# Mixture-of-experts loop: experts dealt over four weight slots, blocks computed in pairs, filled rows alone moved

**Profiler page.** How to read it: one execution, slowest core, us unless ns; L and a number is a source line. 1 busy time by engine, 2 the same in 40 slices (tenths; PEclk the granted TensorE clock), 3 DMA queues, 4 the chain that set the end, 5 groups by cost and what they waited for, 6 DMA issues and landing times.

```text
span 2306.6 us, 30729 instructions
## 1 busy us (share of the span) xinstructions
PE 1895.5 (82%) x11496; PEld 1073.2 (47%) x11496; DVE 618.4 (27%) x1370; ACT 368.0 (16%) x767; POOL 138.4 (6%) x200
## 2 busy tenths in 40 slices
PE   2899987989888888887887389968888888888883
PEld 1544474655544444444444255545644444444441
DVE  1100165534411111111121530255511111111214
ACT  2110133443100000000000231235200000000001
POOL 0000000000000000000000400000010000000002
PEclk7999998988999899889899799979889998999996
DMA  7947103816289999999999822200589999999995
GB/s 277 386 160 268 54 35 110 297 42 246 91 356 419 419 419 419 420 419 419 420 418 420 310 110 73 73 1 1 237 343 420 418 419 420 418 420 419 419 419 195
DMA packets 171811, 670.72 MB, mean 291 GB/s; under 512 B 18202, under 2 KB 18916, under 8 KB 133988
## 3 DMA queue, kind: packets, MB, share of 16 engines
q1 hardware_dynamic: 127060, 551.33, 59.4%
q0 software_dynamic: 21632, 80.75, 9.1%
q10 hardware_dynamic: 23056, 37.77, 4.4%
HBM read 608.97 MB, written 60.82 MB: 290 GB/s over the span
## 4 chain that ended last, share of the span: by engine, by line
PE 54%; DMA 32%; DVE 5%; ACT 3%; SPq 3%; issue 2%; POOL 1%; ACTq 0%; DVEq 0%; POOLq 0%
DMA wreg<-in_w_exp_down 26%; PE bank L803 14%; PE bank L386 7%; PE bank L392 6%; PE bank L819 5%; PE bank L694 4%; PE bank L359 3%; PE bank L718 2%; DMA qkreg<-in_w_exp_down 2%; PE bank L811 2%; DMA vreg<-in_w_exp_down 1%; SPq L930 1%; PE bank L793 1%; SPq L862 1%; PE bank L791 1%
## 5 line engine op out<-in xcount | busy, mean ns | idle before, releaser
L803 PE MATMUL bank<-wreg,hreg 128*64 128x256 f32 x2304 | 334.1, 441 | 110.5 <-DMA wreg<-in_w_exp_down 108.6
L803 PEld LDWEIGHTS bank<-wreg,hreg 128*64 128x64 f32 x2304 | 176.9, 156 | 239.4 <-issue 168.9
L803 PE MATMUL bank<-qkreg,hreg 128*64 128x256 f32 x1152 | 163.9, 434 | 65.3 <-DMA qkreg<-in_w_exp_down 65.1
L1219 ACT ACTIVATE tmp<-bank 128x128 f32<-128x128 f32 x144 | 40.0, 278 | 899.7 <-PE bank L803 899.7
L1690 DVE COPY tmp<-bank 128x128 f32<-128x128 f32 x144 | 42.0, 292 | 499.2 <-PE bank L811 499.2
L803 PE MATMUL bank<-vreg,hreg 128*64 128x256 f32 x1152 | 148.0, 401 | 21.9 <-DMA vreg<-in_w_exp_down 21.9
L386 PE MATMUL bank<-hreg,wreg 128*128 128x512 f32 (+2 forms) x416 | 159.8, 543 | 0.0
L392 PE MATMUL bank<-wreg,hreg 128*128 128x512 f32 (+1 forms) x384 | 157.2, 570 | 2.7 <-ACT hreg L1003 2.7
L803 PEld LDWEIGHTS bank<-qkreg,hreg 128*64 128x64 f32 x1152 | 85.2, 152 | 141.6 <-DMA qkreg<-in_w_exp_down 94.8
L1695 DVE COPY tmp<-bank 128x512 f32<-128x512 f32 x144 | 99.6, 692 | 163.9 <-PE bank L819 163.9
L819 PE MATMUL bank<-wreg,tmp 128*64 128x512 f32 x576 | 135.8, 592 | 0.0
(11 more groups left out here) (255 smaller groups left out, 2024.4 us busy)
## 6 DMA issues: line engine op xcount, KB each, us to landing
wreg<-in_w_exp_gate SPq DMA_DIRECT2D x72, 1024.0 KB, 12.6
wreg<-in_w_exp_up SPq DMA_DIRECT2D x72, 1024.0 KB, 15.1
wreg<-in_w_exp_down SPq DMA_DIRECT2D x72, 1024.0 KB, 18.5
wreg<-in_w_mod SPq DMA_DIRECT2D x18, 2048.0 KB, 8.6
qkreg<-in_w_exp_gate SPq DMA_DIRECT2D x36, 1024.0 KB, 13.2
qkreg<-in_w_exp_up SPq DMA_DIRECT2D x36, 1024.0 KB, 15.3
qkreg<-in_w_exp_down SPq DMA_DIRECT2D x36, 1024.0 KB, 18.7
vreg<-in_w_exp_gate SPq DMA_DIRECT2D x36, 1024.0 KB, 11.9
```

Source lines behind the costliest of these rows:

```text
L803: last = mm(bank[2 + j % 2][m * SLOTS:(m + 1) * SLOTS, 0:2 * P].rearrange("p (a n) -> p a n", a=2), xT[:, k, :], w[:, :, k, m * P:(m + 1) ...
```

**Timings so far.**

| | before |
|---|---|
| three runs, us | 2308.26, 2308.4, 2309.75 |
| span of the profiled execution, us (its device time is not listed apart) | 2306.6 |
| TensorE matmul busy | 1895.5 us, 82% |
| VectorE, ScalarE, GpSimd busy | 618.4, 368.0, 138.4 us |
| DMA, mean over the span | 670.72 MB, 291 GB/s |
| chain that ended last | PE 54%, DMA 32%, DVE 5%, ACT 3%, SPq 3% |
| one expert's gate, up, down load | 1024.0 KB each, 12.6 to 18.7 us from issue to landing |

**Computes.**

```python
D_MODEL, SEQ, CTX_LEN, DEPTH = 1024, 256, 256, 2
N_EXPERTS, TOP_K, N_GROUPS, TOPK_GROUPS, D_EXPERT, MOE_BLOCK = 64, 6, 8, 4, 256, 128
...
def moe_ffn(t, w_router, router_bias, w_eg, w_eu, w_ed, w_sg, w_su, w_sd):
    '''DeepSeek-V3 style MoE on flat tokens t (N, D): sigmoid scores, group-limited top-k on score + bias,
    normalised selected scores times ROUTED_SCALE, SwiGLU experts, plus one shared SwiGLU expert.'''
    n_tok, d = t.shape
    scores = jax.nn.sigmoid(t.astype(jnp.float32) @ w_router.astype(jnp.float32))
    sel = scores + router_bias.astype(jnp.float32)
    grp = sel.reshape(n_tok, N_GROUPS, N_EXPERTS // N_GROUPS)
    grp_score = lax.top_k(grp, 2)[0].sum(-1)
    _, g_idx = lax.top_k(grp_score, TOPK_GROUPS)
    g_mask = jax.nn.one_hot(g_idx, N_GROUPS, dtype=jnp.float32).sum(-2) > 0
    e_mask = jnp.repeat(g_mask, N_EXPERTS // N_GROUPS, axis=-1)
    _, e_idx = lax.top_k(jnp.where(e_mask, sel, -jnp.inf), TOP_K)
    w = jnp.take_along_axis(scores, e_idx, axis=-1)
    w = w / jnp.sum(w, axis=-1, keepdims=True) * ROUTED_SCALE

    n_pairs = n_tok * TOP_K
    flat_e = e_idx.reshape(-1)
    flat_tok = jnp.repeat(jnp.arange(n_tok, dtype=jnp.int32), TOP_K)
    order = jnp.argsort(flat_e, stable=True)
    s_e, s_tok, s_w = flat_e[order], flat_tok[order], w.reshape(-1)[order]
    counts = jnp.bincount(flat_e, length=N_EXPERTS)
    padded = (counts + MOE_BLOCK - 1) // MOE_BLOCK * MOE_BLOCK
    p_end = jnp.cumsum(padded)
    p_start = p_end - padded
    c_start = jnp.cumsum(counts) - counts
    dest = p_start[s_e] + jnp.arange(n_pairs, dtype=jnp.int32) - c_start[s_e]
    n_blocks = (n_pairs + N_EXPERTS * (MOE_BLOCK - 1) + MOE_BLOCK - 1) // MOE_BLOCK
    n_rows = n_blocks * MOE_BLOCK
    row_tok = jnp.full((n_rows,), n_tok, jnp.int32).at[dest].set(s_tok)
    row_w = jnp.zeros((n_rows,), jnp.float32).at[dest].set(s_w)
    block_e = jnp.minimum(jnp.searchsorted(p_end, jnp.arange(n_blocks) * MOE_BLOCK, side='right'),
                          N_EXPERTS - 1).astype(jnp.int32)
    t_pad = jnp.concatenate([t, jnp.zeros((1, d), t.dtype)], axis=0)

    def block_ffn(args):
        b, e = args
        rows = lax.dynamic_slice(row_tok, (b * MOE_BLOCK,), (MOE_BLOCK,))
        xb = t_pad[rows]
        hb = jax.nn.silu(xb @ w_eg[e]) * (xb @ w_eu[e])
        return hb @ w_ed[e]

    y = lax.map(block_ffn, (jnp.arange(n_blocks, dtype=jnp.int32), block_e)).reshape(n_rows, d)
    routed = jax.ops.segment_sum(y * row_w[:, None].astype(y.dtype), row_tok,
                                 num_segments=n_tok + 1)[:n_tok]
    shared = (jax.nn.silu(t @ w_sg) * (t @ w_su)) @ w_sd
    return shared + routed
```

**Change tried.** Expert e always uses slot e % 4. A slot's stream is its 16 experts in order, each repeated for its further blocks, and a round takes one block from each of the four streams; the number of rounds is 16 plus the most further blocks in any stream. Where a slot's next block has the same expert, its loads carry a false condition. Slots 0 and 1, and 2 and 3, form pairs: one pair's gate and up fill two column groups with 512 moving columns, then come the transposes for the next pair, the turn of hidden, and down. Gate and up weights are loaded again as soon as the pair's gate and up are done, down weights after its down. Index lists name row 8192 for empty rows, which the bounds check skips; output rows are scattered to 6 x token + choice, so that SyncE reads them back with plain transfers of three rows per partition. The zero fill of the former output area is gone.

```diff
+def most_rounds(tokens):
+    return NE // NSLOT + tokens * TOPK // SLOTS
+AHEAD = 3
+SKIP = 64
+NOWHERE = 8192.0
...
+    same = (t % NSLOT == j % NSLOT)[:, 0:NE]
+    c["before"] = (same & (t < j)[:, 0:NE]).astype(f)
+    c["upto"] = (same & (t <= j)[:, 0:NE]).astype(f)
+    c["stream"] = (t % NSLOT == np.arange(NSLOT)[None, :]).astype(f)
+    c["turn1"] = (t // NSLOT + 1).astype(f)
+    at = np.arange(NSLOT * most_rounds(TOK))[None, :]
+    c["grid"] = np.where(t % NSLOT == at % NSLOT, at // NSLOT, -1).astype(f)
...
-        yb = [tmp[:, i * 512:(i + 1) * 512] for i in range(NSLOT)]
-        silub, hidb, hidTb = ([tmp[:, at + i * P:at + (i + 1) * P] for i in range(2)] for at in (2048, 2304, 2560))
-        NBACK = 8
-        backb = [(vreg if i < 4 else qkreg)[:, (2 + i % 4) * D:(3 + i % 4) * D] for i in range(NBACK)]
+        yb = [tmp[:, i * D:(i + 1) * D] for i in range(2)]
+        silub, hidb, hidTb = (tmp[:, at:at + 2 * P] for at in (2048, 2304, 2560))
+        NBACK = 3
+        backb = [vreg[:, 0:3 * D], vreg[:, 3 * D:6 * D], qkreg[:, 3 * D:6 * D]]
...
+                done(mm(b[:, 0:NE], xcol.to_broadcast([NE, P]), const("before", NE), start=True, stop=True), ("xs", l))
...
+                done(mm(b[0:NE, 0:1], const("upto", NE), xcol, start=True, stop=True), ("xe", l))
...
+                done(mm(b[0:1, 0:NSLOT], xcol, const("stream", NE), start=True, stop=True), ("nx", l))
...
+                def gate_up(q, h, g):
+                    for i in range(2):
+                        pe.wait_ge(sem(f"gate_up_loaded{l}_{2 * h + i}"), (g + 1) * 32)
+                    ge(pe, sem(f"xT_copied{l}"), q + 1)
+                    w = [slot[2 * h + i][:, 0:4096].rearrange("p (a k n) -> p a k n", a=2, k=KO) for i in range(2)]
+                    xT = xTb[h].rearrange("p (k s) -> p k s", k=KO)
+                    for k in range(KO):
+                        for i in range(2):
+                            last = mm(bank[2 + h][i * SLOTS:(i + 1) * SLOTS, :].rearrange("p (a n) -> p a n", a=2),
+                                      xT[:, k, i * SLOTS:(i + 1) * SLOTS], w[i][:, :, k, :], start=(k == 0), stop=(k == KO - 1))
+                    last.then_inc(sem(f"gate_up{l}"), 1)
+                def hidden_T(q):
+                    ge(pe, sem(f"hidden{l}"), q + 1)
+                    for m in range(2):
+                        last = mm(bank[4][:, m * P:(m + 1) * P], hidb[:, m * P:(m + 1) * P], ident, start=True, stop=True)
+                    last.then_inc(sem(f"hidT{l}"), 1)
+                def down(q, h, g):
+                    for i in range(2):
+                        pe.wait_ge(sem(f"down_loaded{l}_{2 * h + i}"), (g + 1) * 16)
+                    ge(pe, sem(f"hidT_copied{l}"), q + 1)
+                    ge(pe, sem(f"y0_out{l}"), q)
+                    ge(pe, sem(f"y1_out{l}"), q)
+                    w = [slot[2 * h + i][:, 4096:6144].rearrange("p (m n) -> p m n", m=2) for i in range(2)]
                     for m in range(2):
                         for half in range(2):
...
+                            for i in range(2):
+                                last = mm(bank[6 + half][i * SLOTS:(i + 1) * SLOTS, :],
+                                          hidTb[:, m * P + i * SLOTS:m * P + (i + 1) * SLOTS],
+                                          w[i][:, m, half * 512:(half + 1) * 512], start=(m == 0), stop=(m == 1))
                     last.then_inc(sem(f"down{l}"), 1)
...
+                def round_of(g):
+                    for h in range(2):
+                        q = g * 2 + h
+                        gate_up(q, h, g)
+                        tokens_T(q + 1, (h + 1) % 2)
+                        hidden_T(q)
+                        down(q, h, g)
                 tokens_T(0, 0)
...
+                round_of(0)
                 with pe.Fori(1, ng) as g:
...
+                    round_of(g)
...
+            def rows_back(l):
+
+                sp.wait_ge(sem(f"all_stored{l}"), 1)
+                for c in range(nt_of(l) * 2):
+                    if c >= NBACK:
+                        sp.wait_ge(sem(f"added{l}"), (c - NBACK + 1) * 3)
+                    t, half = c // 2, c % 2
+                    sp.dma_start(backb[c % NBACK],
+                                 yd[l][t * P * TOPK:(t + 1) * P * TOPK, :].rearrange("(p k) d -> p (k d)", k=TOPK)
+                                 [:, half * 3 * D:(half + 1) * 3 * D]).then_inc(sem(f"back{l}_{c % NBACK}"), 16)
...
+                def gates(e, j, cond=None):
                     for at, w in ((0, w_exp_gate), (2048, w_exp_up)):
...
+                        sp.dma_start(slot[j][:, at:at + 2048], w[l, bass.ds(e, 1)].rearrange("o (p k) n -> p (o k n)", k=KO), cond=cond)\
+                            .then_inc(sem(f"gate_up_loaded{l}_{j}"), 16)
+                def downs(e, j, cond=None):
+                    sp.dma_start(slot[j][:, 4096:6144].rearrange("p (m n) -> p m n", m=2),
+                                 w_exp_down[l, bass.ds(e, 1)].rearrange("o (m p) n -> p (o m) n", m=2), cond=cond)\
+                        .then_inc(sem(f"down_loaded{l}_{j}"), 16)
                 product(sp, ("m", l, 1, nt - 1))
...
+                gates(0, 0)
+                downs(0, 0)
                 sp.wait_ge(sem(f"h2_{l}"), nt)
...
+                for j in (2, 3):
+                    gates(j, j)
+                    downs(j, j)
                 product(sp, ("sd", l, nt - 1, 1))
...
+                gates(1, 1)
+                downs(1, 1)
                 sp.wait_ge(sem(f"routed{l}"), 1)
...
+                ng = sp.value_load(ngt[0:1, 0:1], min_val=0, max_val=most_rounds(nt * P) - NE // NSLOT) + NE // NSLOT
+                with sp.Fori(1, ng) as g:
+                    for h in range(2):
+                        e = [sp.value_load(tab[0:1, bass.ds(g * NSLOT + 2 * h + i, 1)], min_val=0, max_val=2 * SKIP - 1)
+                             for i in range(2)]
+                        sp.wait_ge(sem(f"gate_up{l}"), g * 2 + h - 1)
+                        for i in range(2):
+                            gates(e[i] % SKIP, 2 * h + i, e[i] < SKIP)
+                        sp.wait_ge(sem(f"down{l}"), g * 2 + h - 1)
+                        for i in range(2):
+                            downs(e[i] % SKIP, 2 * h + i, e[i] < SKIP)
                 ng_before = ng
...
+                    ge(act, sem(f"gate_up{l}"), q - 1)
+                    A(xTb[par][:, 0:512], bank[0][:, :], ACT.Copy)
+                    A(xTb[par][:, 512:1024], bank[1][:, :], ACT.Copy).then_inc(sem(f"xT_copied{l}"), 1)
+                def gate(q, h):
+                    ge(act, sem(f"gate_up{l}"), q + 1)
+                    ge(act, sem(f"hidden{l}"), q)
+                    A(silub, bank[2 + h][:, 0:2 * P], ACT.Silu).then_inc(sem(f"gated{l}"), 1)
+                def y_out(q, h, g):
+                    ge(act, sem(f"down{l}"), q + 1)
+                    ge(act, sem(f"y_stored{l}_{h}"), g * 16)
+                    A(yb[h][:, 0:512], bank[6][:, :], ACT.Copy).then_inc(sem(f"y0_out{l}"), 1)
+                def round_of(g):
+                    for h in range(2):
+                        q = g * 2 + h
+                        gate(q, h)
+                        copy_T(q + 1, (h + 1) % 2)
+                        y_out(q, h, g)
                 copy_T(0, 0)
...
+                round_of(0)
                 with act.Fori(1, ng) as g:
...
+                    round_of(g)
...
+                TT(kept, past[:, NSLOT:nb], past[:, 0:nb - NSLOT], ALU.is_equal)
+                link(STT(named.rearrange("p (g j) -> p g j", j=NSLOT), past.rearrange("p (g j) -> p g j", j=NSLOT), float(NSLOT),
+                         row[0:1, 0:NSLOT].unsqueeze(1).to_broadcast([1, nr, NSLOT]), ALU.mult, ALU.add))
+                STT(tab[:, NSLOT:nb], kept, float(SKIP), named[:, NSLOT:nb], ALU.mult, ALU.add)
...
+                    Lh, Hh = onehots(t, npr)
+                    for k in range(TOPK):
+                        i = t * TOPK + k
+                        TS(Lh[:, k, :], row[:, :], lo[:, i:i + 1], None, ALU.is_equal)
+                        last = TS(Hh[:, k, :], row[:, 0:npr], q6[:, i:i + 1], const("pair1")[:, i:i + 1], ALU.is_equal, ALU.mult)
+                    last.then_inc(sem(f"onehots{l}"), 1)
...
+                hole, rows = rsc[:, 512:512 + npr], rsc[:, 640:640 + npr]
+                link(TS(hole, b[:, 0:npr], 0.0, NOWHERE, ALU.is_equal, ALU.mult))
+                release(STT(rows, b[:, 0:npr], -1.0, hole, ALU.add, ALU.add), key)
                 taken(dve, key)
+                V.tensor_copy(dst[:, 0:min(npr, 2 * nr)], rows[:, 0:min(npr, 2 * nr)])
+                link(TS(hole, rows, 1.0 / TOPK, -(TOPK - 1) / (2.0 * TOPK), ALU.mult, ALU.add))
+                link(TS(hole, hole, ROUND, None, ALU.add))
+                link(TS(hole, hole, -ROUND, None, ALU.add))
+                link(V.tensor_copy(idx[:, 0:npr], hole))
...
+                def hidden(q, h):
+                    ge(dve, sem(f"gated{l}"), q + 1)
```

(101 more changed lines are left out.)

193 lines of the change are left out of this document (47 added, 146 removed).

**Outcome.** Run time went down by 5.4%.

The changed kernel takes 2185.11 us, median of four runs (2183.86 to 2187.17), against 2309.07 us before (2308.26 to 2311.82). The ratio is 0.9461, 95% interval [0.9448, 0.9474]: 5.4% or 124 us faster. The profiled execution's span is 2182.0 us, 124.6 less than the 2306.6 of before.

The account below looks back on a forecast made before the run. DMA traffic was taken to bound the expert loops, TensorE next. Some 50 us off the first loop and 55 off the second gave 2308 - 105 = about 2205 us, 8 times in 10 between 2150 and 2265.

Parts of the forecast that it names:

- That DMA bounds the loops and TensorE comes next: Both expert loops: weight and row traffic sets the pace at 419 GB/s; TensorE, busy 83.52 of 100 us, comes next.
- the removed traffic: Expert loops: 16 of 144 expert loads (50 MB) and empty rows (39 MB) go, some 89 MB or 212 us DMA time.
- the rule of two gathers for each group and two more: Old loops: 40 and 38 gathers, two per group of four blocks plus two, mean 19 and 17 groups.
- The total: Whole kernel: 2308 - 105 = about 2205 us, 8 times in 10 between 2150 and 2265.
- The first loop: First layer's expert loop: 42 pairs at 14.3 us, some held to 15.9 by loads, 610 us, 50 less than before.
- The number of rounds: Expert loops: 16 plus the worst slot's extra blocks, expected 21 in the first layer and 17 or 18 in the second.
- TensorE's price of a pair: Expert loops: a pair of blocks costs TensorE 14.0 us, taken as 14.3 us with an exposed copy before down.
- The waits for weights: First loop: of 42 pairs at 14.3 us, some are held to 15.9 us by loads.
- The second loop: Second layer's expert loop: loads and rows take 480 us, with imperfect overlap 500 to 510, some 55 less than before.
- The strongest way to the other side: Expert loops: experts over 64 rows share one slot, 25 and 19 rounds, 15 us a pair, about 2360 us; slower 0.06.
- The plain reload of the rows: Reading rows back plainly in place of 36 indirect gathers saves perhaps nothing to 5 us.

**Why the prediction was right, and where its steps missed.**

**The main cause, stated outright.** The kernel is 124 us faster because the expert loops move some 90 MB less: 50.3 MB of weights that a slot already held and 40 MB of empty rows. Before, those loops ran at a full DMA share, 410 and 406 GB/s on average and 419 in the middle. With both put back in the changed kernel it took 2320.78 us, 136 more than its 2185.11 and 11 more than the kernel before. Weights alone put back cost 81 us, empty rows alone 49. Everything else in the change (pairs, 512 columns, order, new index work, no zero fill) is together worth minus 11 us at the traffic of before: in the profiled executions the two loops are then 7.9 us shorter than before (655.4 and 586.9 us against 662.3 and 587.9), and the stretches outside them 24.3 us longer. No run takes the traffic out of the kernel before, so what its single blocks would have gained from that is not shown.

**That DMA bounds the loops and TensorE comes next** was right. The prediction put the removed traffic at 89 MB and 212 us of DMA time and held that only part of it would show. Of it 136 us do in the changed kernel. The rest fits TensorE taking over: 17 of 37 distances between one pair of blocks and the next in the first loop are below 13.2 us, where TensorE's own time for a pair is 13.08, and with the weights reloaded only 5 are. The groups of before, 19 and 17, were counted right, but the rule of two gathers for each group and two more gives 36 for 17 groups, not 38: two of the 38 instructions are stores of normalised rows.

**The total** was forecast at 2205 us within 2150 to 2265 and came at 2185. That it came so near is in part luck, for terms of the sum were off both ways. The first loop was forecast at 610 us and took 569.1: the number of rounds makes 57 us less, the price of a pair 46 less, the waits for weights 63 more. In front of the loops another 20 us had no term.

- *The number of rounds.* The step "16 plus the worst slot's extra blocks. I expect 21 in the first layer and 17 or 18 in the second" missed in the first layer. There are 19 and 17, read from GpSimd's gathers, two per round and three ahead. Two rounds too many, four pairs at 14.3 us, are 57 us. An uneven deal was possible; these inputs do not show one.
- *TensorE's price of a pair.* Forecast 14.3 us, 14.0 and an exposed copy of 0.3; measured 13.08. The 14.0 is a sum of durations, and in the rows that it was added up from an operation starts before the one ahead of it has ended. The same two blocks took 13.59 us from start to start before, of which TensorE was busy 13.29. The changed kernel is busy 12.41 us and waits 0.67 for the copy. So 0.7 us of the error are in the adding up, 0.9 us of work really went, and 0.4 came back with the longer wait. Start to start, gate and up went from 7.32 to 7.00 us, down from 3.69 to 3.45, the turn of hidden from 0.84 to 0.61, the transposes from 1.44 to 1.35. It is not the 512 columns: with 256 in the same stretch a pair still took 13.1 us. What fits is that TensorE changes between 64-wide and 128-wide tiles twice for a pair, not six times; an estimate from these numbers is 0.2 us a change. That was argued from the order of instructions, and no run here shows it by itself. The Trainium skill (TensorEngine Tiling (Array Packing), Key Properties) says that changing the tiling mode drains TensorE.
- *The waits for weights.* The step "42 pairs at 14.3 us, some held to 15.9 by loads" put them at 9 us over the 601 of TensorE's price. Measured, 38 pairs at 13.08 us are 497 us, and the loop took 72 more. TensorE sat idle for 47 us of it in front of gate and up, and was busy 496.3 us where 38 times 12.41 are 471.6, at a granted clock of 0.95 over the loop. Loaded rounds and light ones do not average: where a round loads its experts, its first pair takes about 20 us, and a round without loads cannot fall below TensorE's 13.08 us a pair. The 15.9 us is besides the load of a pair with the second layer's filled rows; the first layer's 3072 rows over 42 pairs give 16.4.
- *A later start.* No term stood for the index work in front of the loops. VectorE writes one-hot tables 128 wide for worst-case rounds where they had been 58 wide, in 48 instructions for four tiles instead of 12: from 602.75 to 609.8 us before, from 603.49 to 615.2 after. The last expert load ahead of the first loop is issued at 623.79 us, before at 618.46. Then the first pair needs both of its experts, where one block had started with one, and TensorE waits 6.68 us for them. The first loop starts 11.2 us later. The stretch between the loops is 8.5 us longer: the last expert load there comes 3.4 us later, and behind it TensorE waits 8.77 us for the first pair's gathered rows, before 4.12. That is 20 us in all.

Two blocks before and a pair after, busy us of PE, PEld, DVE, ACT, POOL with instructions, then granted clock, DMA share, GB/s:

```profile
909.00:922.59 13.59, 13.29 (x95) 7.29 (x93) 3.23 (x7) 1.16 (x3) 1.14 (x2) 1.00 1.02 417
```

```profile
1176.88:1189.96 13.08, 12.41 (x63) 5.80 (x61) 1.54 (x3) 2.06 (x4) 2.41 (x4) 1.00 0.43 158
```

VectorE in front of the first loop, one tile of four before, and then the first two of six choices of a tile after; last the first gate and up of the changed kernel:

```profile
602.75 0.96 DVE L1659 TENSOR_TENSOR hreg<-cst,tmp 128x768 f32<-128x768 f32 x1
603.62 0.52 DVE L1661 TENSOR_TENSOR tmp<-cst,tmp 128x348 f32<-128x348 f32 x1
604.17 0.40 DVE L1663 TENSOR_SCALAR tmp<-tmp,cst 128x348 f32<-128x348 f32 x1
```

```profile
603.49 0.29 DVE L1689 TENSOR_SCALAR hreg<-cst,tmp 128x128 f32<-128x128 f32 x1
603.69 0.34 DVE L1690 TENSOR_SCALAR hreg<-cst,tmp 128x128 f32<-128x128 f32 x1
603.94 0.28 DVE L1689 TENSOR_SCALAR hreg<-cst,tmp 128x128 f32<-128x128 f32 x1
604.14 0.34 DVE L1690 TENSOR_SCALAR hreg<-cst,tmp 128x128 f32<-128x128 f32 x1
```

```profile
633.57 8.88 PE L825 MATMUL bank<-wreg,hreg 128*64 128x512 f32 x32 [6.68 <-DMA wreg<-in_w_exp_up]
```

A tile took 1.74 us before (602.75 to the next at 604.49) and takes six times 0.45 us after, 2.7.

**The second loop** was right in kind: DMA holds it in nearly all rounds, 32 to 34 us for four experts and their rows. It was forecast to gain 55 us and gained 49.7, but two errors cancel in that. It was to take 500 to 510 us and took 538.2. Its bytes were right (373 GB/s over 538.2 us are 200.7 MB, 201.4 were reckoned), and the loss by imperfect overlap was not 20 to 30 us over 480 but 58. The loop before was reckoned at 555 to 565, that is 595 less the 30 us of the four experts loaded ahead, and took 587.9; in the first layer, reckoned at 660 before and measured at 662.3, the sum left these 30 us in.

**The strongest way to the other side**, that busy experts fall into one slot and make 25 and 19 rounds at 15 us a pair, about 2360 us, did not come: 19 and 17 rounds, 13.08 us.

**The plain reload of the rows** was put at nothing to 5 us. After the last down matmul starts, 37.3 us remain in place of 38.7, so 1.4 us in the second layer. The first layer's reload lies in the stretch between the loops; there VectorE's weighted sum starts 13.7 us after the last down matmul has started, 10.2 before.

**What the order of the loads is worth** could not be read from the sum. With gate and up weights released only after down, the kernel took 2217.81 us, 33 more. That the early release thereby makes up for slots that come free only in pairs is argued; the run shows what it is worth in this kernel, not why.

**What to carry to other kernels.**

Where a loop runs at a full DMA share, count the bytes that need not move, and then ask which engine is next and at what price for one step; the gain ends there. When the change rests on data (how many rounds a deal of experts takes), the count is a term of its own with its own range: here it was 57 us off. Where some rounds load and others do not, work out each kind by its own limit and add them: nearly one price for all pairs left out 63 us of waits here. Take the price of a step from start to start, not as a sum of durations that overlap. And worst-case sizes move into the setup: index tables more than twice as wide and a stricter start took back 20 us outside the loops.

**What the runs showed of the hardware.**

A row that the bounds check skips still shows as a packet, but takes hardly any DMA time. The changed kernel and the one with all rows moved both count 22464 packets in the software queue, for 40.94 and 81.80 MB. Packets under 512 B are 23578 and 13594, and the difference, 9984, is just the number of skipped rows (5376 gathered, 4608 stored). The queue's share of the 16 engines is 5.0% of 2182.0 us and 9.2% of 2234.6, 109 and 206 us; the 96 us between them are what 40.86 MB take at about 424 GB/s, so nothing measurable is left for the skipped packets.

A wait for weights can cost more than itself. TensorE idled 5.35 us, its granted clock was then 0.50 of full speed, 1.2 GHz, and gate and up took 9.71 us instead of 7.07. The next reload, which waits for them, was issued at 1809.42, and the DMA share was 0.87 and 0.86 in the windows around it; that the late reload is the reason is argued from the order of events. First TensorE's timeline, then windows (busy us of PE, PEld, DVE, ACT, POOL, with instructions; granted clock, DMA share, GB/s), both of the changed kernel in the second loop:

```profile
1799.26 9.71 PE L825 MATMUL bank<-wreg,hreg 128*64 128x512 f32 x32 [5.35 <-DMA wreg<-in_w_exp_up]
```

```profile
1800.00:1803.00 3.00, 3.00 (x10) 0.96 (x8) 0.00 (x0) 0.00 (x0) 0.00 (x0) 0.50 1.01 414
...
1806.00:1809.00 3.00, 3.00 (x15) 0.82 (x11) 0.00 (x0) 0.00 (x0) 0.00 (x0) 1.00 0.87 358
1809.00:1812.00 3.00, 2.33 (x16) 1.91 (x18) 0.85 (x2) 1.47 (x3) 0.56 (x2) 1.00 0.86 310
```

Even a loop that DMA holds is not at 419 GB/s throughout: the second one averages 373, its thin last rounds among that, against 406 before.

SyncE's issue of a 1 MB load took 0.34 us for the first of a pair's six, and 2.50, 1.97 and 3.05 us for the last three, some microseconds later; what held them is not shown:

```profile
1788.13 0.34 SPq L955 DMA_DIRECT2D qkreg<-in_w_exp_gate  x1
...
1790.43 2.50 SPq L955 DMA_DIRECT2D vreg<-in_w_exp_up  x1
1793.94 1.97 SPq L960 DMA_DIRECT2D qkreg<-in_w_exp_down  x1
1795.99 3.05 SPq L960 DMA_DIRECT2D vreg<-in_w_exp_down  x1
```
